# Gate and up weights of an expert: 512 rows in one load of 4 MB instead of two loads of 2 MB

**Profile.** The page is one execution under the profiler, slowest core; times in us unless marked ns, Lnnn a source line. Parts: engine busy times, 40 slices in busy tenths (PEclk is TensorE's granted clock), DMA queues, the critical chain, the costliest instruction groups (busy, mean ns, idle before and its releaser), DMA issues.

```text
span 1169.8 us, 13476 instructions
## 1 busy us (share of the span) xinstructions
PE 1114.6 (95%) x5451; PEld 489.5 (42%) x5451; DVE 270.1 (23%) x559; ACT 178.9 (15%) x391; POOL 22.9 (2%) x47
## 2 busy tenths in 40 slices
PE   7999999999999999999999999999999999999997
PEld 5988888743333333333333333333333333333332
DVE  1535775442111111211111111111111111111112
ACT  2422332021111111111111111111111111111102
POOL 0340000000000000000000000000000000000000
PEclk9999999999999999999999999999999999999999
DMA  9753524689999999999999999999999999999996
GB/s 317 253 168 151 217 72 144 253 346 380 430 431 430 431 432 430 432 431 431 432 431 432 431 431 431 431 430 432 431 432 431 432 430 432 431 431 432 431 430 274
DMA packets 52355, 440.97 MB, mean 377 GB/s; under 512 B 9967, under 2 KB 11305, under 8 KB 27881
## 3 DMA queue, kind: packets, MB, share of 16 engines
q1 hardware_dynamic: 51556, 439.60, 90.1%
q0 software_dynamic: 528, 0.92, 0.3%
q10 hardware_dynamic: 244, 0.10, 0.0%
HBM read 439.15 MB, written 1.05 MB: 376 GB/s over the span
## 4 chain that ended last, share of the span: by engine, by line
PE 58%; DMA 32%; DVE 6%; ACT 2%; issue 1%; DVEq 0%; SPq 0%; ACTq 0%
PE ps L900 34%; DMA ring<-in_w_gate_up 25%; PE ps L574 8%; DMA chunk<-in_w_gate_up 4%; DMA ring<-in_w_down 4%; PE ps L813 2%; PE ps L831 2%; PE ps L921 2%; DVE a_sb L1564 2%; DVE g_sb L1560 1%; DVE g_sb L1556 1%; PE ps L951 1%; PE ps L622 1%; ACT s_sb L1194 1%; PE ps L914 1%
## 5 line engine op out<-in xcount | busy, mean ns | idle before, releaser
L900 PE MATMUL ps<-ring,xe 128*64 128x512 f32 x1664 | 367.5, 594 | 22.1 <-DMA ring<-in_w_gate_up 22.1
L900 PEld LDWEIGHTS ps<-ring,xe 128*64 128x64 f32 x1664 | 116.6, 137 | 257.5 <-issue 204.7
L1556 DVE TENSOR_SCALAR g_sb<-ps 128x512 f32<-128x512 f32 x32 | 22.1, 692 | 740.2 <-PE ps L900 740.2
L900 PE MATMUL ps<-ring,aT 128*64 128x512 f32 x768 | 170.1, 595 | 0.0
L574 PE MATMUL ps<-bufB,raw 128*128 128x256 f32 x512 | 112.8, 379 | 0.0
L574 PEld LDWEIGHTS ps<-bufB,raw 128*128 128x128 f32 x512 | 96.3, 190 | 12.6
L1194 ACT ACTIVATE s_sb<-g_sb 128x512 f32<-128x512 f32 x32 | 20.1, 630 | 494.2 <-DVE g_sb L1556 494.2
L900 PEld LDWEIGHTS ps<-ring,aT 128*64 128x64 f32 x768 | 53.0, 137 | 100.0 <-issue 100.0
L900 PE MATMUL ps<-chunk,xe 128*64 128x512 f32 x384 | 85.3, 594 | 5.4 <-DMA chunk<-in_w_gate_up 5.4
L921 PE MATMUL ps<-y_sb,scat 64*128 64x512 f32 x256 | 72.2, 640 | 0.0
L900 PE MATMUL ps<-bufB,onehot 128*64 128x512 f32 x256 | 60.4, 592 | 0.1
(11 more groups left out here) (247 smaller groups left out, 683.9 us busy)
## 6 DMA issues: line engine op xcount, KB each, us to landing
ring<-in_w_gate_up SPq DMA_DIRECT2D x104, 2048.0 KB, 40.2
ring<-in_w_down SPq DMA_DIRECT2D x49, 2048.0 KB, 40.4
chunk<-in_w_gate_up SPq DMA_DIRECT2D x24, 2048.0 KB, 39.1
chunk<-in_w_down SPq DMA_DIRECT2D x14, 2048.0 KB, 41.1
raw<-in_w_in SPq DMA_DIRECT2D x18, 1024.0 KB, 7.3
raw<-in_w_out SPq DMA_DIRECT2D x4, 1024.0 KB, 5.0
raw<-in_w_mem_kv SPq DMA_DIRECT2D x2, 1024.0 KB, 6.7
raw<-in_w_up_nsa SPq DMA_DIRECT2D x4, 512.0 KB, 6.2
```

Source lines behind the costliest of these rows:

```text
L900: m = pe.matmul(ps[SLOTS * h:SLOTS * (h + 1), bank, :], lhs, rhs[:, 512 * h:512 * (h + 1)], start=start, stop=True, skip_group_check=True)
L1556: dve.tensor_scalar(g_sb[:, :], ps[:, GATE_BANK, :], LIMIT, None, ALU.min).then_inc(e_g, 1)
```

**Starting point.**

| | before |
|---|---|
| time, median of 3 runs | 1172.81 us (1172.27 to 1175.35) |
| time of the profiled execution | 1172.02 us |
| its span | 1169.8 us |
| TensorE (PE) busy | 1114.6 us, 95% |
| VectorE (DVE) busy | 270.1 us, 23% |
| ScalarE (ACT) busy | 178.9 us, 15% |
| bytes moved | 440.97 MB, mean 377 GB/s |
| TensorE waited in matmuls of line 900 for gate and up chunks | 22.1 us (25 times) and 5.4 us (6 times) |

**Reference program.**

```python
def clamped_swiglu(gu):
    gate, up = gu[..., :D_FF], gu[..., D_FF:]
    gate = jnp.minimum(gate, SWIGLU_LIMIT)
    up = jnp.clip(up, -SWIGLU_LIMIT, SWIGLU_LIMIT)
    return (up + 1.0) * (gate * jax.nn.sigmoid(SWIGLU_ALPHA * gate))

def moe_ffn(h, w_router, b_router, w_gate_up, b_gate_up, w_down, b_down):
    B, S, D = h.shape
    hf = h.reshape(B * S, D)
    logits = (hf @ w_router + b_router).astype(jnp.float32)
    top_val, top_idx = lax.top_k(logits, TOP_K)
    weights = jax.nn.softmax(top_val, axis=-1)
    combine = jnp.sum(jax.nn.one_hot(top_idx, N_EXPERTS, dtype=jnp.float32) * weights[..., None], axis=1)
    out = jnp.zeros_like(hf)
    for e in range(N_EXPERTS):
        y = clamped_swiglu(hf @ w_gate_up[e] + b_gate_up[e]) @ w_down[e] + b_down[e]
        out = out + combine[:, e:e + 1].astype(hf.dtype) * y
    return out.reshape(B, S, D)
```

**Modification.** The rows of gate and up are dealt to partitions by fours, so that 512 rows are 32 KB in one piece per partition. In steady state, and for the first three pairs behind the loop, one load of 4 MB fills two neighbouring places, is issued when both are free, and raises one semaphore, that of the even place. The first ten chunks, and the last two of gate and up, are still loads of 2 MB (16 KB out of each 32 KB). TensorE waits for the whole pair before either of its chunks and still counts each chunk as multiplied by itself. The ninth and tenth place are made neighbours, and ScalarE's copy of the gathered tokens turns them in the new order.

```diff
--- before.py
+++ after.py
@@ -274,16 +274,17 @@
         sigw, = stacked(*slot(7, 3), ("sigw", [P, 24 * T]))
 
 
-        late_at = top[0]
+        pbuf = sb("pbuf", [P, 3, 2, 512])
+        qm = sb("qm", [P, 2, T])
+        pcT = sb("pcT", [P, 2, T])
         onsa = sb("onsa", [P, 4, T])
         opool = sb("opool", [P, 2, T])
         omem = sb("omem", [P, 2, T])
         x_sb = sb("x_sb", [P, NT, D])
-        chunks = [ring[:, i] for i in range(LOW)]
-        chunks += [sb("chunk8", [P, 4, D], at=top[0])[:, :, :], sb("chunk9", [P, 4, D], at=late_at)[:, :, :]]
-        pbuf = sb("pbuf", [P, 3, 2, 512])
-        qm = sb("qm", [P, 2, T])
-        pcT = sb("pcT", [P, 2, T])
+        outer = sb("outer", [P, 2, 4, D], at=ring_at + LOW * 2 * slot_bytes)
+        assert top[0] == ring_at + 2 * RING * slot_bytes
+        chunks = [ring[:, i] for i in range(LOW)] + [outer[:, i] for i in range(RING - LOW)]
+        two_chunks = [ring[:, 2 * i:2 * i + 2] for i in range(LOW // 2)] + [outer[:, :]]
         bufA_at = top[0]
         bufA = sb("bufA", [P, 2 * D])
         cst1, braw = stacked(bufA_at, 8 * D, ("cst1", [P, NF - NK]), ("braw", [P, 512]))
@@ -422,7 +423,7 @@
         w_upp = ins["w_up_pool"][0].rearrange("(k p) n -> p k n", p=P)
         w_upm = ins["w_up_mem"][0].rearrange("(k p) n -> p k n", p=P)
         w_o = ins["w_out"][0].rearrange("(k p) n -> p k n", p=P)
-        w_gu = ins["w_gate_up"][0].rearrange("e (k p r) n -> e p k (r n)", p=P, r=2)
+        w_gu = ins["w_gate_up"][0].rearrange("e (k p r) n -> e p k (r n)", p=P, r=4)
         w_dn = ins["w_down"][0].rearrange("e (k p r) n -> e p k (r n)", p=P, r=4)
         x_d = ins["x"][0].rearrange("(t p) d -> p t d", p=P)
         mem_d = ins["mem"][0].rearrange("(t p) d -> p t d", p=P)
@@ -431,18 +432,36 @@
         def load_chunk(eng, e, i, s):
 
 
-            src, k = (w_gu, i) if i < 4 else (w_dn, i - 4)
+            landed = s // 2 * 2 if i < 4 else s
+            return eng.dma_start(chunks[s].rearrange("p k n -> p (k n)"), chunk_source(e, i)).then_inc(ring_landed[landed], 16)
+
+        def chunk_source(e, i):
+            if i < 4:
+                src, k, n = w_gu, i // 2, slice(4 * D * (i % 2), 4 * D * (i % 2 + 1))
+            else:
+                src, k, n = w_dn, i - 4, slice(0, 4 * D)
             src = src[e] if isinstance(e, int) else src[bass.ds(e, 1)].rearrange("a p k n -> (a p) k n")
-            return eng.dma_start(chunks[s].rearrange("p k n -> p (k n)"), src[:, k, :]).then_inc(ring_landed[s], 16)
+            return src[:, k, n]
+
+        def load_two(eng, e, i, s):
+
+            src = w_gu[e] if isinstance(e, int) else w_gu[bass.ds(e, 1)].rearrange("a p k n -> (a p) k n")
+            return eng.dma_start(two_chunks[s // 2].rearrange("p c k n -> p (c k n)"), src[:, i // 2, :]).then_inc(ring_landed[s], 16)
 
         def load_first(eng, j):
 
             return load_chunk(eng, j // EXPERT_CHUNKS, j % EXPERT_CHUNKS, j)
 
-        def chunk_landed(eng, b, q, i):
+        def chunk_landed(eng, b, q, i, gate):
+
 
             j = EXPERT_CHUNKS * q + i
-            eng.wait_ge(ring_landed[j % RING], b * (16 * EXPERT_CHUNKS * UNROLL // RING) + 16 * (j // RING + 1))
+            per_block = 16 * EXPERT_CHUNKS * UNROLL // RING
+            first = 0 if j % RING // 2 == 2 else 16
+            if j % 2 == 0 or gate:
+                eng.wait_ge(ring_landed[j % RING // 2 * 2], b * per_block + (16 * (j // RING + 1) + first))
+            else:
+                eng.wait_ge(ring_landed[j % RING], b * 16 + 16)
             return chunks[j % RING]
 
         def last_order(c):
@@ -535,9 +554,14 @@
 
             def load_next(b, j):
 
-                e = b * UNROLL + (j + RING) // EXPERT_CHUNKS
-                sp.wait_ge(e_mul, b * (UNROLL * EXPERT_CHUNKS) + (j + 1))
-                load_chunk(sp, expert_of(e), (j + RING) % EXPERT_CHUNKS, j % RING)
+
+                e, i = b * UNROLL + (j + RING) // EXPERT_CHUNKS, (j + RING) % EXPERT_CHUNKS
+                if i < 4 and i % 2 == 0:
+                    sp.wait_ge(e_mul, b * (UNROLL * EXPERT_CHUNKS) + (j + 2))
+                    load_two(sp, expert_of(e), i, j % RING)
+                elif i >= 4:
+                    sp.wait_ge(e_mul, b * (UNROLL * EXPERT_CHUNKS) + (j + 1))
+                    load_chunk(sp, expert_of(e), i, j % RING)
 
             sp.wait_ge(s_rounds, 1)
             more_rounds = sp.value_load(rounds[0:1, 0:1], min_val=0, max_val=ROUNDS - 1)
@@ -548,8 +572,17 @@
             for j in range(UNROLL * EXPERT_CHUNKS - RING):
                 load_next(last, j)
             for c in range(LEFT * EXPERT_CHUNKS):
-                sp.wait_ge(e_mul, last * (UNROLL * EXPERT_CHUNKS) + (UNROLL * EXPERT_CHUNKS - RING + c + 1))
                 q, k = last_order(c)
+                two = k < 4 and c < 6
+                if two and k % 2:
+                    continue
+                sp.wait_ge(e_mul, last * (UNROLL * EXPERT_CHUNKS) + (UNROLL * EXPERT_CHUNKS - RING + c + (2 if two else 1)))
+                if k < 4 and not two:
+                    sp.dma_start(chunks[c % RING].rearrange("p k n -> p (k n)"), chunk_source(NE - LEFT + q, k)).then_inc(ring_landed[c % RING], 16)
+                    continue
+                if two:
+                    load_two(sp, NE - LEFT + q, k, c % RING)
+                    continue
                 if c < LEFT * EXPERT_CHUNKS - 1:
                     load_chunk(sp, NE - LEFT + q, k, c % RING)
                 else:
@@ expert and last_two: each chunk_landed gets True for gate and up, False for down
-                gate_up(n, par, lambda i: chunk_landed(pe, b, par, i))
+                gate_up(n, par, lambda i: chunk_landed(pe, b, par, i, True))
...
-                gate_up(n, 1, lambda i: chunk_landed(pe, b, (i + 4) // EXPERT_CHUNKS, (i + 4) % EXPERT_CHUNKS))
+                gate_up(n, 1, lambda i: chunk_landed(pe, b, (i + 4) // EXPERT_CHUNKS, (i + 4) % EXPERT_CHUNKS, i < 2))
...
@@ -1182,8 +1215,8 @@
 
             def copy_gathered(n):
                 act.wait_ge(e_ga, n + 1)
-                act.activation(xg[:, :].rearrange("q (j r p) -> q j r p", j=2, r=2),
-                               ps[:, TOKEN_BANK, :].rearrange("q (j p r) -> q j r p", j=2, r=2), ACT.Copy).then_inc(e_xg, 1)
+                act.activation(xg[:, :].rearrange("q (r p) -> q r p", r=4),
+                               ps[:, TOKEN_BANK, :].rearrange("q (p r) -> q r p", r=4), ACT.Copy).then_inc(e_xg, 1)
 
             def copy_tokens(n):
                 act.wait_ge(e_xt, n + 1)
```

More of the change, by code:

```diff
@@ L971, in expert @@
                 turn_tokens(n + 1)
-                down(n, aT, lambda i: chunk_landed(pe, b, par, 4 + i))
+                down(n, aT, lambda i: chunk_landed(pe, b, par, 4 + i, False))
             def last_two(b):
                 n = b * UNROLL + 1
-                gate_up(n - 1, 0, lambda i: chunk_landed(pe, b, i // EXPERT_CHUNKS, i % EXPERT_CHUNKS))
+                gate_up(n - 1, 0, lambda i: chunk_landed(pe, b, i // EXPERT_CHUNKS, i % EXPERT_CHUNKS, True))
                 gather(n)
@@ L984, in last_two @@
                 turn_tokens(n)
-                gate_up(n, 1, lambda i: chunk_landed(pe, b, (i + 4) // EXPERT_CHUNKS, (i + 4) % EXPERT_CHUNKS))
+                gate_up(n, 1, lambda i: chunk_landed(pe, b, (i + 4) // EXPERT_CHUNKS, (i + 4) % EXPERT_CHUNKS, i < 2))
                 pe.wait_ge(e_at, n)
-                w = chunk_landed(pe, b, 8 // EXPERT_CHUNKS, 8 % EXPERT_CHUNKS)
+                w = chunk_landed(pe, b, 8 // EXPERT_CHUNKS, 8 % EXPERT_CHUNKS, False)
                 for r in range(4):
@@ L992, in last_two @@
                 turn_rows(n, False)
-                w = chunk_landed(pe, b, 9 // EXPERT_CHUNKS, 9 % EXPERT_CHUNKS)
+                w = chunk_landed(pe, b, 9 // EXPERT_CHUNKS, 9 % EXPERT_CHUNKS, False)
                 for r in range(4):
@@ L998, in last_two @@
                 pe.wait_ge(e_at, n + 1)
-                w = chunk_landed(pe, b, 10 // EXPERT_CHUNKS, 10 % EXPERT_CHUNKS)
+                w = chunk_landed(pe, b, 10 // EXPERT_CHUNKS, 10 % EXPERT_CHUNKS, False)
                 for r in range(4):
```

**After the run.** Change in run time: +0.27%.

The changed kernel takes 1175.63 us (median of 7 runs; 1175.36 to 1177.26) against 1172.45 us (also 7 runs; 1171.92 to 1175.35) before: 3.2 us more, ratio 1.0027, 95% interval 1.0017 to 1.0037. It is slower by a little, and clearly so.

What follows compares the result with a forecast made beforehand. The prediction took the load stream, plus the work behind the last landings, to set the end. Its terms, 3.4 + 2.0 - 2.0 = +3.4 us on 1172.8, gave 1176.2 us, range 1169.5 to 1179.5.

Steps and rivals of the forecast that it cites:

- a hole in the load stream at the start of the expert stage: Start of expert stage: with no queue, pairs wait for their second place, a loss never made up: +3.4 us.
- TensorE running late behind a pair at the end: Expert 30, gate and up: third chunk starts only with the fourth, all behind it 3.6 us later; 2.0 us reach the end.
- a gain from longer pieces: All paired loads: fewer, longer pieces give back at most 7 us; 2 us taken.
- the two holes that the prediction computed: Start of expert stage: first pair's data begin 0.7 us after earlier loads end; second pair leaves a hole of 2.8 us.
- Its 2.4 us from an issue to the data: Start of expert stage: data resume some 2.4 us after a load is issued.
- three waits behind it: Behind expert 30's fourth gate and up chunk TensorE waited only 0.15, 0.27 and 1.22 us, so 2.0 us reach the end.
- The step that failed: Expert 30: third chunk, as a pair, starts at the fourth's landing, 1118.40, making all behind it 3.6 us later.
- TensorE needs about 28.4 us: Expert stage, per expert: the period less TensorE's wait of 0.85 us, close to the loads' 29.2 us.
- a cost of 14 ns per piece: Read from opening loads, 368 GB/s at full share against 427 in the stage; would give back at most 7 us.
- slower by over 0.3%: Whole kernel: the changed kernel takes over 0.3% longer than before; chance 0.42.
- within 0.3%: Whole kernel: the changed kernel's time stays within 0.3% of before; chance 0.45.
- strongest way to the other side: Whole kernel: not slower, as the longer pieces give back the whole 7 us, time 1171; no chance of its own given.

**Why the prediction was right, and where a step was off.**

The forecast was slower by about 0.3%, 1176.2 us; measured were 1175.63 us, 3.2 us above before. It rested on three terms: a hole in the load stream at the start of the expert stage (+3.4), TensorE running late behind a pair at the end (+2.0), and a gain from longer pieces (-2.0).

**The main cause: the load stream, which paces the kernel, runs dry for about 3 us when the expert stage starts.** At 268 us nothing is queued, and each place that TensorE frees feeds the DMA engines almost directly. A pair waits for its second place, 3.4 us after the first. Between 265 and 300 us the stream moved 352 GB/s instead of 389, which is 3.0 us at the steady 431 GB/s. With only the first two pairs loaded singly, 389 GB/s were back, the last gate and up chunk of expert 30 landed 2.99 us earlier, and the kernel took 1172.71 instead of 1175.63 us. The mechanism was right, and its size, 3.4 us, was 0.4 too large; the two holes that the prediction computed, 0.7 and 2.8 us, add up to 3.5. Its 2.4 us from an issue to the data looks too long: after the issue at 268.00 us the engines of the kernel before moved 16 GB/s up to 269 and 262 GB/s from 269 to 270 us. That did no harm, because a hole is the difference of two such times. Nothing is seen of the loss on TensorE, equally busy in that stretch: it still lives on ten chunks loaded ahead, and in the changed kernel its first wait for gate and up comes at 596 us. The loss comes out later, when that lead is used up, and stays whole to the end, because a stream that is the limit cannot catch up.

**Second, the end: near in amount, wrong in place.** The prediction said that TensorE is 3.6 us late behind expert 30's last pair of gate and up, and that three waits behind it (0.15, 0.27 and 1.22 us before the change) take 1.64 us of that back, so that 2.0 us reach the end. Behind the landing of that pair the kernel took 53.7 instead of 51.4 us, so 2.3. Counted from the landing, TensorE was late by 3.10 us at the first group of matmuls for down (1147.27 - 1119.77 against 1142.80 - 1118.40), by 2.71 at the next and by 2.27 at the last. The prediction did not see that behind the wait of 1.22 us for a load there stood another: 0.77 us of waiting for ScalarE's copy of y remained, and the last step took back only 0.44 us.

The step that failed was to put the lateness on expert 30's own pair. With that pair single the kernel took 1176.92 us, no gain in the measured time, and TensorE went through expert 30 without a wait, because it was already late from expert 29's pair. In two pairs of traces it made the way from expert 29's pair to the end 1.0 us shorter, half of the 2.0 us. With single landings in 28, 29 and 30 the end was paced by the loads again, and the kernel took 1174.03 us, 1.6 us less; with the first two pairs single as well it took 1170.51 us, 2.2 us less than with those two alone.

That error has a root in another: "TensorE needs about 28.4 us" per expert was read from expert 30, which has 1.14 us of bias matmuls ahead of it and a wait of only 0.85 us. Experts ahead of it wait twice, as expert 29 in the kernel before, shown here with the bias matmuls:

```profile
1084.37 3.65 PE L900 MATMUL ps<-ring,xe 128*64 128x512 f32 x16 [0.53 <-DMA ring<-in_w_gate_up]
1089.19 3.65 PE L900 MATMUL ps<-ring,xe 128*64 128x512 f32 x16 [1.17 <-DMA ring<-in_w_gate_up]
...
1105.56 1.14 PE L1037 MATMUL ps<-bdn,cbT 32*128 32x512 f32 x8
```

So TensorE needs 27.5 of 29.2 us. That is the rate at which it works off lateness: 1.7 us per expert, and a pair's 3.6 us take two or three experts.

**Third, the longer pieces: right in kind, the size a guess.** With the same order of issues and the same waits but pieces of 16 KB in loads of 2 MB, the stream landed 1.90 us later, 1.5 us if the later start of the stage in that trace is taken off, and the kernel took 1177.94 us, 2.3 us more. The kernel with the first two pairs loaded singly and 57 long ones landed 1.3 us earlier than the kernel before, both counted from the first refill of a place in the ring. The 2 us assumed lay between nothing and 7 us, and 7 us was a cost of 14 ns per piece read off the kernel's opening loads, with start-up and other sizes in it, as the prediction said. The trace has 7552 data pieces less, 472 for each of 16 engines; 1.5 to 1.90 us over these is 3.2 to 4.0 ns each, not 14. The Trainium skill, "DMA: Bandwidth & Descriptors", "Why small descriptors are slow (HBM only)", speaks of a fixed overhead of about 3 cycles per packet; with the 850 MHz of its section "Where 436 GB/s comes from", and each piece taken as one packet, that would be an estimate of 1.7 us for 472 pieces. The measured 1.5 to 1.90 us agree with it in size, here at pieces of 16 KB, though the saved loads are in them too.

So the sum came closer than its parts. The start was 0.4 us too large and the end 0.3 us too small, and that the size chosen for the pieces fitted was luck. The terms as measured, 3.0 and 2.3 less 1.3 to 1.9, give 3.4 to 4.0 us; the spans differ by 3.7 and the medians by 3.2. The prediction gave 0.42 to slower by over 0.3% and 0.45 to within 0.3%; the measured 0.27% lies within, right beside the line on which the forecast stood.

The prediction's strongest way to the other side, pieces that give back 7 us, did not come about. But the change could be made to gain: with the first two pairs single and single landings in the last experts, the kernel took 1170.51 against 1172.21 us, 0.16% faster than before (interval of the ratio 0.9975 to 0.9993).

**What to carry to other kernels.**

Where a queue of loads is the limit, a larger load costs nothing while many are queued, and its whole extra wait where none is: look at the start of the stream, by stretches of 5 us, before the steady state. A coarser landing makes the consumer late by the work of the part that came early; whether that matters is read from the waits behind it. To undo it before a certain point, begin as many steps ahead as the lateness divided by the slack per step. Take that slack from several periods, not from the last one, which can carry extra work. And compare traces from a common event, such as the first refill of the stage, before a small gain is called missing: an unrelated delay of 2 us ahead of it can hide a gain of 1 us.

**What the runs showed of the hardware that was not expected.**

TensorE's granted clock fell now and then once the waits were merged. In the kernel before, no stretch of 20 us from 300 to 1160 us shows a granted clock under 1.00, at waits of up to 1.3 us for gate and up. In the changed kernel two do (0.91), each right behind a wait of 1.9 us, while fourteen other waits of 1.9 us passed without a fall; in the kernel with each 4 MB load split in two of 2 MB there were eight, at waits of 2.0 us. One of the two, as timeline of TensorE and by stretch in the changed kernel:

```profile
683.46 8.78 PE L933 MATMUL ps<-ring,xe 128*64 128x512 f32 x32 [1.93 <-DMA ring<-in_w_gate_up]
...
712.56 7.09 PE L933 MATMUL ps<-outer,xe 128*64 128x512 f32 x32 [0.24 <-DMA outer<-in_w_gate_up]
```

```profile
684.00:688.00 4.00, 4.00 (x14) 1.25 (x12) 0.00 (x0) 0.00 (x0) 0.00 (x0) 0.62 1.00 426
688.00:692.00 4.00, 4.00 (x20) 1.29 (x18) 0.00 (x0) 0.00 (x0) 0.00 (x0) 1.00 1.08 463
```

After 1.93 us without a matmul the same 32 matmuls took 8.78 instead of 7.09 us, with the clock at 0.62 on average over 4 us, that is partly at the lower of its two levels, 1.2 GHz. The next wait was 0.24 instead of 1.9 us: here the slack took it up whole. The latest fall in any of these traces is in the kernel with split loads, in expert 28:

```profile
1063.33 8.78 PE L937 MATMUL ps<-ring,xe 128*64 128x512 f32 x32 [2.05 <-DMA ring<-in_w_gate_up]
...
1092.47 7.09 PE L937 MATMUL ps<-ring,xe 128*64 128x512 f32 x32 [0.27 <-DMA ring<-in_w_gate_up]
```

It too was taken up by the next wait, that of expert 29, and expert 30 waited 0.85 us as usual. What a fall in the last two experts would cost, no trace shows.
